# LayerNorms run per token group inside the last down-projection and the out-projection of a hybrid decoder layer

### What is the reference?

```python
x = layer_norm(ALPHA * x + 0.5 * swiglu_ffn(x, ffn1_w_gate, ffn1_w_up, ffn1_w_down), ln1_g, ln1_b)
u = x @ w_in + b_in
q, k, v, conv_in = split(u)
attn_out = sliding_window_attention_with_sinks(q, k, v, attn_sinks)   # window 128
conv_out = conformer_conv_group(conv_in, conv_dw_w, conv_dw_b, conv_ln_g, conv_ln_b)
mixed = concatenate([attn_out, conv_out]) @ w_out + b_out
x = layer_norm(ALPHA * x + mixed, ln2_g, ln2_b)
x = layer_norm(ALPHA * x + 0.5 * swiglu_ffn(x, ffn2_w_gate, ffn2_w_up, ffn2_w_down), ln3_g, ln3_b)
```

### Which lines change?

LN1, LN2 and LN3 are no longer stages of their own. The last block of a down-projection, and the out-projection, now loop over the token groups outside and the weight chunks inside, and the LayerNorm of a group (statistics, finalize, normalize) is put in program order right after the group's last chunk. The weight chunks of these stages are therefore loaded once for each group: the last block of `w1d` three times, that of `w2d` twice and `wout` twice. The inner code of the down-projection moves into a function; two switches from the environment, which are not set, go away.

```diff
--- before.py
+++ after.py
@@ -274,8 +274,9 @@
             witems.append(colchunk(win, j))
         for cc in range(8):
             witems.append(colchunk(win, 10 + cc)); witems.append(colchunk(win, 18 + cc))
-        for kk in range(KC):
-            witems.append(colchunk(wout, kk))
+        for rep in range(2):
+            for kk in range(KC):
+                witems.append(colchunk(wout, kk))
         for j in range(NFC):
             witems.append(colchunk(w2g, j)); witems.append(colchunk(w2u, j))
 
@@ -339,6 +340,8 @@
                           reads=[("lnt", ti), "lnnmr"], writes=[("lnt", ti)])
                     emit_out(k, t0, n, ln_t[:, ti, 0:n], ("lnt", ti))
 
+            if groups == "single":
+                return lambda t0, n: (finalize(t0, n, *stats(t0, n)), normalize(t0, n))
             pend = stats(*groups[0])
             for gi, (t0, n) in enumerate(groups):
                 nxt = stats(*groups[gi + 1]) if gi + 1 < len(groups) else None
@@ -371,18 +374,33 @@
                           reads=[tkey, "cst"], writes=xkeys("r", k, t0, n))
             return emit
 
-        def ffn(Wd, groups, tagn):
+        def ffn(Wd, groups, tagn, after_group):
             with ExitStack() as ph:
                 hT = sb(f"hT{tagn}", [128, FB, T], BF16, ph)
                 sil = sb(f"sil{tagn}", [128, 2, 512], F32, ph)
                 dring = sb(f"dring{tagn}", [128, 2, FB, 512], BF16, ph)
                 ditems = []
                 for fb in range(NFB):
-                    for dq in range(4):
-                        src = Wd[fb * FB * 128:(fb + 1) * FB * 128, dq * 512:(dq + 1) * 512].rearrange("(c p) d -> p c d", p=128)
-                        ditems.append([(src, None)])
+                    for rep in range(1 if fb < NFB - 1 else len(groups)):
+                        for dq in range(4):
+                            src = Wd[fb * FB * 128:(fb + 1) * FB * 128, dq * 512:(dq + 1) * 512].rearrange("(c p) d -> p c d", p=128)
+                            ditems.append([(src, None)])
                 ds = WStream(ditems, 2, f"d{tagn}", lambda s, sel: dring[:, s])
                 si = 0
+
+                def down(sd, dq, grp):
+                    for dk in range(4):
+                        kk = dq * 4 + dk
+                        for (t0, n) in grp:
+                            pd, kd = psum_f()
+                            for c in range(FB):
+                                tr.op("pe", lambda e: e.matmul(pd[:, 0:n], dring[:, sd, c, dk * 128:(dk + 1) * 128],
+                                                               hT[:, c, t0:t0 + n], start=(c == 0), stop=(c == FB - 1)),
+                                      reads=[(f"d{tagn}", sd)] + xkeys("h", c, t0, n), writes=[kd], sig=(c == FB - 1))
+                            tr.op("dve", lambda e: e.scalar_tensor_tensor(r[:, kk, t0:t0 + n], pd[:, 0:n], 0.5, r[:, kk, t0:t0 + n],
+                                                                          ALU.mult, ALU.add),
+                                  reads=[kd] + xkeys("r", kk, t0, n), writes=xkeys("r", kk, t0, n))
+
                 for fb in range(NFB):
                     ds.prefetch()
                     for c in range(FB):
@@ -392,25 +410,23 @@
                             proj_group(sg, t0, n, pg, kg)
                             proj_group(su, t0, n, pu, ku)
                             s_i = si % 2; si += 1
-                            tr.op("act", lambda e, s_i=s_i, pg=pg: e.activation(sil[:, s_i, 0:n], pg[:, 0:n], AF.Silu),
+                            tr.op("act", lambda e: e.activation(sil[:, s_i, 0:n], pg[:, 0:n], AF.Silu),
                                   reads=[kg], writes=[("sil", s_i)])
-                            tr.op("dve", lambda e, s_i=s_i, pu=pu, c=c: e.tensor_tensor(hT[:, c, t0:t0 + n], sil[:, s_i, 0:n], pu[:, 0:n], ALU.mult),
+                            tr.op("dve", lambda e: e.tensor_tensor(hT[:, c, t0:t0 + n], sil[:, s_i, 0:n], pu[:, 0:n], ALU.mult),
                                   reads=[("sil", s_i), ku], writes=xkeys("h", c, t0, n))
                         ws.prefetch()
-                    for dq in range(4):
-                        sd = ds.get()
-                        for dk in range(4):
-                            kk = dq * 4 + dk
-                            for (t0, n) in groups:
-                                pd, kd = psum_f()
-                                for c in range(FB):
-                                    tr.op("pe", lambda e, c=c, pd=pd: e.matmul(pd[:, 0:n], dring[:, sd, c, dk * 128:(dk + 1) * 128],
-                                                                              hT[:, c, t0:t0 + n], start=(c == 0), stop=(c == FB - 1)),
-                                          reads=[(f"d{tagn}", sd)] + xkeys("h", c, t0, n), writes=[kd], sig=(c == FB - 1))
-                                tr.op("dve", lambda e, pd=pd, kk=kk: e.scalar_tensor_tensor(r[:, kk, t0:t0 + n], pd[:, 0:n], 0.5, r[:, kk, t0:t0 + n],
-                                                                                            ALU.mult, ALU.add),
-                                      reads=[kd] + xkeys("r", kk, t0, n), writes=xkeys("r", kk, t0, n))
-                        ds.prefetch()
+                    if fb < NFB - 1:
+                        for dq in range(4):
+                            sd = ds.get()
+                            down(sd, dq, groups)
+                            ds.prefetch()
+                    else:
+                        for grp in groups:
+                            for dq in range(4):
+                                sd = ds.get()
+                                down(sd, dq, [grp])
+                                ds.prefetch()
+                            after_group(*grp)
                 tr.barrier()
 
         with ExitStack() as ph:
@@ -437,10 +453,7 @@
         G2 = [(128, 512), (640, 512)]
 
         if stage >= 1:
-            if not os.environ.get("K_SKIP_FFN"):
-                ffn(w1d, G3, 1)
-            if not os.environ.get("K_NO_LN"):
-                layernorm(KC, rsrc, rkeys, G3, avgD, ln_main_out(C_LN1G, C_LN1B, D_ALN1G, D_ALN1B))
+            ffn(w1d, G3, 1, layernorm(KC, rsrc, rkeys, "single", avgD, ln_main_out(C_LN1G, C_LN1B, D_ALN1G, D_ALN1B)))
 
         def mixer():
             with ExitStack() as m1:
@@ -656,24 +669,24 @@
                     if k < 8:
                         return qT[:, k, t0 - 128:t0 - 128 + n], [("q", k, t) for t in tiles_of(t0, n)]
                     return hall[:, k - 8, t0 - 128:t0 - 128 + n], [("hglu", k - 8)]
-                for kk in range(KC):
-                    s_ = ws.get()
-                    for (t0, n) in G2:
+                ln2 = layernorm(KC, rsrc, rkeys, "single", avgD, ln_main_out(C_LN2G, C_LN2B, D_ALN2G, D_ALN2B))
+                for (t0, n) in G2:
+                    for kk in range(KC):
+                        s_ = ws.get()
                         p, kp = psum_f()
                         proj_group(s_, t0, n, p, kp, src_fn=mixed_src)
                         tr.op("dve", lambda e: e.scalar_tensor_tensor(r[:, kk, t0:t0 + n], p[:, 0:n], cst[:, C_BOUT + kk:C_BOUT + kk + 1],
                                                                       r[:, kk, t0:t0 + n], ALU.add, ALU.add),
                               reads=[kp, "cst"] + xkeys("r", kk, t0, n), writes=xkeys("r", kk, t0, n))
-                    ws.prefetch()
+                        ws.prefetch()
+                    ln2(t0, n)
                 tr.barrier()
-            layernorm(KC, rsrc, rkeys, G2, avgD, ln_main_out(C_LN2G, C_LN2B, D_ALN2G, D_ALN2B))
 
         if stage >= 2:
             mixer()
 
         if stage >= 3:
-            ffn(w2d, G2, 2)
-            layernorm(KC, rsrc, rkeys, G2, avgD, ln_main_out(C_LN3G, C_LN3B, 0, 0, final=True))
+            ffn(w2d, G2, 2, layernorm(KC, rsrc, rkeys, "single", avgD, ln_main_out(C_LN3G, C_LN3B, 0, 0, final=True)))
 
         with ExitStack() as ph:
             ot = sb("ot", [128, 2, D], F32, ph)
```

### What did one profiled run look like?

How to read it: one execution, slowest core, us unless ns; L and a number is a source line. 1 busy time by engine, 2 the same in 40 slices (tenths; PEclk the granted TensorE clock), 3 DMA queues, 4 the chain that set the end, 5 groups by cost and what they waited for, 6 DMA issues and landing times.

```text
span 3043.3 us, 37414 instructions; the slowest of 8 cores (3018.9 to 3043.3 us)
## 1 busy us (share of the span) xinstructions
PE 2709.8 (89%) x14320; PEld 1425.0 (47%) x14320; DVE 795.7 (26%) x1509; ACT 484.6 (16%) x922; POOL 367.3 (12%) x353
## 2 busy tenths in 40 slices
PE   3999999999999995599777599489999999999982
PEld 3566666666666653256333244134444444444432
DVE  3012211211211124501676421710210210210227
ACT  2000000000000014311466402310000000000032
POOL 0110011011011101311000010311011011011001
PEclk7999999999999997699998799689999999999996
DMA  6875576476567610276200074098578578577202
GB/s 168 74 69 61 75 71 65 66 75 64 65 78 67 66 20 1 28 69 65 28 1 1 0 70 42 0 94 80 73 77 81 73 76 75 79 75 70 39 1 111
DMA packets 504767, 181.81 MB, mean 60 GB/s; under 512 B 456976, under 2 KB 502160, under 8 KB 502416
## 3 DMA queue, kind: packets, MB, share of 16 engines
q0 software_dynamic: 501712, 160.97, 51.0%
q1 hardware_dynamic: 2880, 18.44, 1.7%
HBM read 331.96 MB, written 8.39 MB: 112 GB/s over the span
## 4 chain that ended last, share of the span: by engine, by line
PE 82%; DVE 8%; DMA 3%; issue 3%; ACT 2%; POOL 1%; DVEq 0%; POOLq 0%; ACTq 0%; SPq 0%
PE psf L297 52%; PE psf L407 21%; PE psf L313 3%; PE psf L310 3%; DVE ln_t L336 2%; DVE ln_t L338 2%; PE psf L631 2%; DMA xt<-xin 1%; POOL r L361 1%; DMA wring<-w2g 1%; DVE dgring L613 1%; DVE ln_rstd L327 1%; DMA wring<-w1g 1%; DVE stt L542 1%; ACT ln_rstd L550 1%
## 5 line engine op out<-in xcount | busy, mean ns | idle before, releaser
L297 PE MATMUL psf<-xb,wring 128*128 128x384 bf16 (+1 forms) x8160 | 1521.4, 349 | 125.4 <-ACT xb L358 81.8
L297 PEld LDWEIGHTS psf<-xb,wring 128*128 128x128 bf16 x8160 | 800.9, 98 | 844.9 <-issue 164.7
L407 PE MATMUL psf<-hT,dring 128*128 128x384 bf16 (+1 forms) x3520 | 648.4, 347 | 0.0
L407 PEld LDWEIGHTS psf<-hT,dring 128*128 128x128 bf16 x3520 | 344.4, 98 | 302.7
L397 DVE TENSOR_TENSOR hT<-sil,psf 128x384 bf16<-128x384 f32 (+1 forms) x220 | 133.7, 608 | 1200.6 <-PE psf L297 1197.6
L395 ACT ACTIVATE sil<-psf 128x384 f32<-128x384 f32 (+1 forms) x220 | 117.1, 533 | 1695.0 <-PE psf L297 1695.0
L410 DVE SCALAR_TENSOR_TENSOR r<-psf,r 128x384 f32<-128x384 f32 (+1 forms) x320 | 195.7, 611 | 451.5 <-PE psf L407 451.5
L313 PE MATMUL psf<-ln_sq,avgD 128*128 128x512 f32 (+1 forms) x224 | 105.8, 554 | 26.3 <-ACT ln_sq L308 26.3
L631 PE MATMUL psf<-hall,dgring 128*128 128x512 bf16 x496 | 127.1, 412 | 1.9 <-DVE dgring L613 1.9
L308 ACT ACTIVATE ln_sq<-r 128x512 f32<-128x512 f32 (+1 forms) x112 | 64.9, 583 | 381.0 <-DVE r L410 168.1
L338 DVE TENSOR_TENSOR ln_t<-ln_t,ln_nmr 128x512 f32<-128x512 f32 (+1 forms) x128 | 110.0, 860 | 13.3
(11 more groups left out here) (89 smaller groups left out, 1095.9 us busy)
## 6 DMA issues: line engine op xcount, KB each, us to landing
dring<-w1d POOLq DMA_DIRECT2D x16, 1408.0 KB, 12.2
wring<-w1g POOLq DMA_DIRECT2D x44, 512.0 KB, 9.0
wring<-w1u POOLq DMA_DIRECT2D x44, 512.0 KB, 9.5
wring<-w2g POOLq DMA_DIRECT2D x44, 512.0 KB, 8.1
wring<-w2u POOLq DMA_DIRECT2D x44, 512.0 KB, 8.2
dring<-w2d POOLq DMA_DIRECT2D x16, 1408.0 KB, 11.1
wring<-win POOLq DMA_DIRECT2D x25, 512.0 KB, 7.1
xt<-xin SPq DMA_DIRECT2D x9, 1024.0 KB, 6.2
```

What stands on the lines that cost most here:

```text
L297: tr.op("pe", lambda e: e.matmul(out_ps[:, 0:n], wring[:, slot, k, :], ap, start=(k == 0), stop=(k == nk - 1)), reads=[("w", slot)] + keys ...
L407: tr.op("pe", lambda e, c=c, pd=pd: e.matmul(pd[:, 0:n], dring[:, sd, c, dk * 128:(dk + 1) * 128], hT[:, c, t0:t0 + n], start=(c == 0), st ...
```

### What were the times without the change?

| what | value |
|---|---|
| three timed runs | 3050.4, 3091.3, 3482.3 us (median 3091.3) |
| profiled execution, its own time | 3044.3 us |
| its span, slowest core (5) | 3043.3 us; cores 3018.9 to 3043.3 |
| granted TensorE clock, cores | 0.944 to 0.951 |
| PE busy | 2709.8 us (89%) |
| DVE, ACT, POOL busy | 795.7 (26%), 484.6 (16%), 367.3 us (12%) |
| chain that ended last | PE 82%, DVE 8%, DMA 3%, issue 3%, ACT 2% |
| software DMA queue | 160.97 MB, 51.0% of the time of 16 DMA engines |
| last block of FFN1's down-projection, then LN1 | to 1116 us; LN1 1116 to 1262 |
| out-projection, then LN2 | to 1858.8 us; LN2 to 1982 |
| last block of FFN2's down-projection, then LN3 and output | to 2899.8 us; to the end at 3043 |

### What did the forecast say?

The prediction took PE to bound the kernel almost everywhere, with gains possible only in the three LayerNorms. Terms of +8, +28, -1 and +8 (clock) summed to +43 us on about 3055: 3100 us, range 3055 to 3175.

### What happened to the run time?

The kernel now needs 1.6% more time.

The changed kernel is slower by 1.56%: the ratio to the kernel before is 1.0156, 95% interval 1.0105 to 1.0206, whose upper end lies just beyond 2%. Its profiled execution took 3092.7 us, with a span of 3091.5 us on its slowest core (again core 5), against 3043.3 us. Undisturbed executions are compared, except that in the profile of the second experiment cores 0 and 1 had already lost 33 and 40 us ahead of the changed stages. PE did not get more to do (2688.4 us busy against 2709.8); it waits longer.

The account below looks back on a forecast made before the run.

Parts of the forecast that it names:

- seven PSUM tiles: Under a normalize, PE gets only seven tiles into the next group: 12.5 us of 27 (384 columns), 17 of 36 (512).
- FFN1 with LN1: FFN1's part with LN1: 232 us before, 240 after, so +8; first group 35, later ones about 57 each.
- Out-projection with LN2: Out-projection and LN2: 233 us before, 261 after, so +28; first group 72, second 103, statistics 26 each, last normalize 34.
- The 5.6 us a chunk: Load time of an out-projection chunk: 7.34 MB in 0.656 of 120 us, against 3.4 us of PE.
- FFN2 with LN3: FFN2's part with LN3, output included: 220 us before, 219 after, so -1; groups 41 and 65, statistics 26 each, output 27.
- Clock: Lower PE clock after each new stall: about 2 us at four boundaries, +8.
- The rival outcome: Over 2% slower: bursts of loads from all cores run slower than single ones, giving 3150 us; chance 0.35.

Follow-up runs that it names:

- the second experiment: The changed kernel with the repeated loads left out, so later token groups multiply by whatever lies in the slot; ratio 0.9997 to the kernel before.

### Why was the prediction right?

The forecast was 3100 us, a loss of 43 us, from PE held up behind the queues of DVE and POOL and by repeated loads; measured were +1.56% and, on the traces, 48 us on the slowest core or 44 us in the mean over cores. The mechanism was right. That the total came so close was partly luck, since errors of opposite sign cancelled.

**Main cause.** The weights that are loaded once for each token group cost about 50 us, and nothing is gained against them because PE still waits behind the normalize. With those loads left out of the changed kernel it took as long as the kernel before (ratio 0.9997, interval 0.9959 to 1.0034). Most of their cost in the changed kernel is exposed because they are issued late: POOL issues the DMAs and also writes the residual in the normalize, and a load waits behind up to 16 such writes. With these writes moved to ACT the ratio was 1.0025 instead of 1.0156, and PE's waits for loads in these stages fell from 89.5 to 40.6 us. Some 9 us of the saving came from a faster normalize on DVE instead, and 8 us went to new waits for evictions in the out-projection.

**Why no gain stood against it.** The prediction had PE stop after seven PSUM tiles, with 12.5 us of work in the 27 us of a normalize (384 columns) and 17 in 36 (512). The trace shows 12.7 us of matmuls, then a wait of 17.7 us, and for 512 columns, in the last block of FFN2, 16.8 us and then 17.9. With the normalize spread channel by channel behind the evictions, and the repeated loads kept, these waits went and the kernel took 3034 and 3037 us. With the repeated loads left out as well it took 2990 us, 50 us less than before. So the interleaving is worth up to 50 us, if the weights need not be loaded again; as coded it got none of it. The Trainium skill, in "TensorE: Matmul & The Clock Gate", section "Architectural detail: the array is 16× 32×32, not 1× 128×128", calls ACT and DVE strict first-in first-out queues; the trace agrees, as the evictions moved only when the normalize was through.

**FFN1 with LN1: +8 forecast, about +24 measured.** The first group was put at 35 us and took 39.4 on core 5: PE waited 7.9 us for its third weight chunk and then ran 88 matmuls in 17.2 us instead of 14.5. These are not repeated loads; with the repeated loads left out a wait of 6.5 us stayed, because one group uses up the chunks in a third of the PE time. The later groups, put at 57 us, took 61.4 and 58.7. A missed term is the barrier. It used to stand before the LayerNorm, so that the mixer's first matmuls ran under the last normalize; now it stands after it, PE waits 29.4 us and then does 96 matmuls in 18.7 us at a clock of 0.84. With the barriers moved back this stage was 7.3 us shorter.

**Out-projection with LN2: +28 forecast, +17 measured over this and FFN2's body.** For the stage itself the forecast was close: 261 us forecast, 259.8 measured on core 5 (1763.0 to 2022.8), against 234 before. The second group was right: 103 us forecast, 105.8 measured (1852.5 to 1958.3), with the wait of 36.1 us for a load behind the normalize. The first group was mis-sized: 72 us forecast, 62 measured (1763.0 to 1825.0, from its second chunk on). The 5.6 us a chunk had been worked out as if the DMA engines could do no more than a share of 1: 7.34 MB in 0.656 of 120 us. At need the share read 1.34, and the loads came every 4.2 us in the first group (15 issues from 1764.0 to 1822.1) and every 4.6 us in the second (512 KB at 115 GB/s). Statistics took 27.5 us a group where 26 had been put, and the last wait 36.9 where 34 had. What brings the sum down to +17 lies behind the stage: FFN2's wait of 11.4 us for its third pair of weights, which the kernel before had, is gone, since PE starts FFN2 later; with the barrier moved back, 8.7 us of it came back.

**FFN2 with LN3: -1 forecast, +7 measured.** Each of the two groups took about 3 us more than counted (44.5 for 41, 68 for 65), by load waits of 4.6 and 7.7 us and a lower clock behind them; the statistics took 27.5 us each for 26, and the output stretch 30.2 for 27.

**Clock: +8 forecast.** As a sum over all stops this term was too small. The three stretches of 88 matmuls that follow a wait in FFN1's last block take 17.2, 17.3 and 16.6 us instead of 14.5, some 8 us alone. The mixer's first 96 cost another 3, the chunks behind waits in the out-projection's second group 6, and the two stretches in FFN2's last block 3, all of it inside the stage numbers above. The kernel before pays such costs too, behind its LayerNorms, and the mean granted clock differs little (0.947 before, 0.945 after), so the net cost was not separated.

**The rival outcome.** Over 2% slower was to come from bursts of loads that all cores make at once, with a 28.2 us wait for `w2g` as the sign of it. That figure is a load's time from issue to landing; PE waited 11.4 us of it, and the load had been issued only at 1984.6, behind the normalize and two down chunks. Whether cores slow each other's loads was not tested. With the loads repeated in the old order the kernel did lose 2.9%, at 126 to 132 GB/s and about 11 us for each down chunk against 7.2 us of PE. In the changed kernel the statistics between groups leave time for loads (at 118 GB/s, 2.4 MB or most of two down chunks move under the 20.5 us). That this is what keeps its loss at 1.6% fits the traces, but no run tested it alone.

### What carries over to other kernels?

In this kernel, interleaving a vector stage with matmuls pays only if the weights need not be loaded again and the next group's work is interleaved instruction by instruction in every in-order queue that both need: here the evictions on DVE and the DMA issues on POOL. A reordering that reads weights again must be costed as DMA time per PE time in its own stretch (11 us against 7.2), not as a share of the span, where the DMA engines looked half idle. Even without repeats, a group-outer loop asks for each chunk in one group's time. And a barrier or an allocation scope that moves with the code is part of the change.

### What did the runs show of the hardware?

A DVE add with both inputs in SBUF slows down while POOL reads SBUF: 802 ns with the residual write on POOL, 558 ns with it on ACT (384 columns), and 884 against 692 ns for 512. The Trainium skill, in "SBUF — State Buffer", section "Who interferes with whom", says that a DVE instruction with two SBUF inputs contends with a GpSimd instruction that reads SBUF; the runs agree. Over the kernel it is 27 us of DVE time (109.2 less 82.1), only part of it on PE's path.

Short stops cost more than themselves. In the old order with repeated loads each stop of 5.6 to 7.2 us was followed by 88 matmuls in 16.2 to 17.4 us instead of 14.5, with a granted clock of 0.83 to 0.92 over those windows, that is, partly at 1.2 GHz and partly at 2.4.
